# A hybrid attention and ConvFFN layer on eight cores: halves gated ahead of the root, modulation while the second transposes are read, a packed input weight, and a new order of steps

**Trace summary.** How to read it: one execution, slowest core, us unless ns; L and a number is a source line. 1 busy time by engine, 2 the same in 40 slices (tenths; PEclk the granted TensorE clock), 3 DMA queues, 4 the chain that set the end, 5 groups by cost and what they waited for, 6 DMA issues and landing times.

```text
span 450.9 us, 7506 instructions; the slowest of 8 cores (446.2 to 450.9 us)
## 1 busy us (share of the span) xinstructions
PE 357.6 (79%) x2698; PEld 193.2 (43%) x2698; DVE 211.3 (47%) x351; ACT 191.7 (43%) x344; POOL 109.9 (24%) x148
## 2 busy tenths in 40 slices
PE   0131997599959897777889366999799999999994
PEld 0121353355525453334434133666455555444441
DVE  1113125613335534535425946776577777422332
ACT  4320026624646644646763325454344555322111
POOL 8200122002424431111110205356432333300000
PEclk9996789589999998699999887988889999999998
DMA  7999999999999799997500892099997000011112
GB/s 167 199 170 159 150 258 210 187 241 222 153 198 158 118 150 153 167 174 113 92 1 1 131 201 43 1 149 161 172 173 140 2 0 1 0 48 47 49 52 88
DMA packets 19684, 55.24 MB, mean 123 GB/s; under 512 B 1824, under 2 KB 8384, under 8 KB 17728
## 3 DMA queue, kind: packets, MB, share of 16 engines
q0 software_dynamic: 13840, 43.11, 57.9%
q1 hardware_dynamic: 5808, 11.65, 8.8%
HBM read 88.94 MB, written 5.78 MB: 210 GB/s over the span
## 4 chain that ended last, share of the span: by engine, by line
PE 62%; DMA 15%; DVE 9%; issue 6%; ACT 6%; POOL 2%; DVEq 0%; ACTq 0%; POOLq 0%
PE pp L701 14%; PE pp L719 12%; PE pp L521 11%; PE pp L706 9%; DMA wka<-w_a 9%; DMA wm<-w_mod 5%; PE pp L766 4%; PE pp L698 3%; PE pp L513 2%; DVE ytmp L1036 2%; PE pp L684 2%; PE pp L640 1%; PE pp L570 1%; ACT yjunk L871 1%; DVE h2T L1021 1%
## 5 line engine op out<-in xcount | busy, mean ns | idle before, releaser
L701 PE MATMUL pp<-h2T,wu 128*128 128x512 bf16 x272 | 68.6, 398 | 2.8 <-DVE ta L1076 2.8
L941 ACT ACTIVATE PT<-pp 128x516 bf16<-128x516 f32 (+5 forms) x52 | 41.7, 813 | 43.1 <-PE pp L640 16.6
L902 ACT ACTIVATE ta<-pp,cst_s 128x772 f32<-128x772 f32 x34 | 33.8, 995 | 56.9 <-PE pp L706 56.9
L513 PE MATMUL pp<-identb,xn 128*128 128x128 bf16 x128 | 13.5, 275 | 49.1 <-DVE xn L1018 44.4
L706 PE MATMUL pp<-h2T,wu 128*128 128x260 bf16 (+1 forms) x352 | 49.2, 292 | 4.0 <-DVE h2T L1214 4.0
L1073 DVE SCALAR_TENSOR_TENSOR ta<-pp,cst_s,ta 128x771 f32<-128x771 f32 x34 | 34.7, 1021 | 27.1 <-ACT ta L902 27.1
L1334 POOL TENSOR_TENSOR aTb<-ta,ta 128x772 bf16<-128x772 f32 x17 | 31.0, 1822 | 65.8 <-DVE ta L1076 65.8
L719 PE MATMUL pp<-wd,aTb 128*128 128x512 bf16 x204 | 46.1, 379 | 0.9 <-POOL aTb L1334 0.9
L706 PEld LDWEIGHTS pp<-h2T,wu 128*128 128x128 bf16 x352 | 36.2, 103 | 18.9 <-issue 7.2
L701 PEld LDWEIGHTS pp<-h2T,wu 128*128 128x128 bf16 x272 | 27.6, 102 | 31.0 <-issue 11.0
L1076 DVE SCALAR_TENSOR_TENSOR ta<-pp,cst_s,ta 128x771 f32<-128x771 f32 x34 | 34.7, 1021 | 3.5
(11 more groups left out here) (203 smaller groups left out, 580.8 us busy)
## 6 DMA issues: line engine op xcount, KB each, us to landing
wm<-w_mod POOLq DMA_DIRECT2D x12, 1024.0 KB, 24.2
wu<-w_up POOLq DMA_DIRECT2D x22, 512.0 KB, 13.9
wd<-w_down POOLq DMA_DIRECT2D x11, 512.0 KB, 20.5
HB<-nabias POOLq DMA_DIRECT2D x4, 580.5 KB, 12.5
xP<-xp SPq DMA_DIRECT2D x4, 512.0 KB, 12.6
xws<-xw POOLq DMA_DIRECT2D x4, 512.0 KB, 61.4
wo<-w_out POOLq DMA_DIRECT2D x1, 2048.0 KB, 17.1
Gbc<-gsc SPq DMA_DIRECT2D x2, 1024.0 KB, 14.1
```

Of the source, the lines that this page charges most:

```text
L513: ins = pe.e.transpose(out=psb[BANKS[st][0]][:, kc * 128:kc * 128 + p], in_=xn[i % 2][0:p, kc * 128:(kc + 1) * 128], identity=identb[0:p, ...
L701: pe.e.matmul(ps[b], lhsT=w[:, kc, gv, :], rhs=h2T[:, kc, 0:512], start=(kc == 0), stop=(kc == 7))
L902: act.e.activation(out=t_, in_=pu, func=AF.Identity, bias=cbT[:, ch:ch + 1], scale=cwT[:, ch, 1:2]).then_inc(act_ffn.h, act_ffn.tick(("mid ...
L941: act.e.activation(out=PT[u % 4][:, :, 0:width], in_=src, func=AF.Exp).then_inc(act_attn.h, act_attn.tick(("exp", u)))
```

**Timings so far.**

| quantity | value |
| --- | --- |
| device time, median of 3 runs | 459.69 us (458.81 to 461.82) |
| span of the profiled execution, slowest core (core 3) | 450.9 us |
| spans of all cores | 446.2 to 450.9 us |
| TensorE busy | 357.6 us (79%) |
| VectorE, ScalarE, GpSimd busy | 211.3, 191.7, 109.9 us |
| mean granted TensorE clock, by core | 0.913 to 0.932 |
| DMA, mean | 123 GB/s, 55.24 MB in 19684 packets |
| loading and first norms, TensorE busy 7.96 of the first 46 us | first projection starts at 46.08 us |
| up projection with sample columns, 279 to 391 us | TensorE busy 109.18 us |
| down projection, 391 to 447 us | TensorE busy 52.61 us |
| TensorE matmul and VectorE reading PSUM for a gated row (L1036) | 379 to 408 ns for 512 columns; 1.29 us for 1024 |

**Task.**

```python
def rmsnorm(x, g):
    xf = x.astype(jnp.float32)
    var = jnp.mean(xf * xf, axis=-1, keepdims=True)
    return (xf * lax.rsqrt(var + EPS)).astype(x.dtype) * g

def adaln(cond, w_mod, b_mod):
    m = (jax.nn.silu(cond) @ w_mod + b_mod)[:, None, :]
    return jnp.split(m, 6, axis=-1)

def modulate(h, shift, scale):
    return h * (1 + scale) + shift

def merge_heads(oa, ob, g_a, g_b, w_out):
    return jnp.concatenate([rmsnorm(oa, g_a), rmsnorm(ob, g_b)], axis=-1) @ w_out

def conv_ffn(h, w_up, conv_w, conv_b, w_down):
    u = h @ w_up
    up = jnp.pad(u, ((0, 0), (1, 1), (0, 0)))
    u = up[:, :-2] * conv_w[0] + up[:, 1:-1] * conv_w[1] + up[:, 2:] * conv_w[2] + conv_b
    gate, val = jnp.split(u, 2, axis=-1)
    return (jax.nn.silu(gate) * val) @ w_down

# in reference(), for the sample rows
        sh1, sc1, gt1, sh2, sc2, gt2 = adaln(c, w_mod[l], b_mod[l])
        h = modulate(rmsnorm(xs, g_mix_pre[l]), sh1, sc1)
        qa, ka, va, qb, kb, vb = project(h, w_in[l])
        qb = rope_2d(qb).reshape(Bs, T, KV_B, G_B, HEAD_DIM)
        kb = rope_2d(kb)
        oa = neighborhood_attn(qa, ka, va, cache_a_k[:, l], cache_a_v[:, l], rpb_a[l])
        ob = window_attn(qb, kb, vb, cache_b_k[:, l], cache_b_v[:, l], sink_b[l])
        xs = xs + gt1 * rmsnorm(merge_heads(oa, ob, g_grp_a[l], g_grp_b[l], w_out[l]), g_mix_post[l])
        h = modulate(rmsnorm(xs, g_ffn_pre[l]), sh2, sc2)
        xs = xs + gt2 * rmsnorm(conv_ffn(h, w_up[l], conv_w[l], conv_b[l], w_down[l]), g_ffn_post[l])
```

**Patch.**

- Each post-norm tile is handled in halves of 512 columns: as a half of wo or dn is ready, ScalarE sums its squares and VectorE multiplies it by the gate into SBUF; after the root, one VectorE operation scales by it and adds x. The halves of wo use banks 6 and 7.
- For the two sample tiles, the second transposes are read out of PSUM with scale and shift applied, four blocks of 128 by VectorE and four by ScalarE, each block signalled by itself; the halo columns get two small operations (m2H). m2O and its flag multiplies are gone.
- The sample's output projection starts with its second four chunks (woA), which need group gn 4 alone; the first four follow gn 5.
- w_in is packed on the host so that each partition reads one contiguous run; bytes and casts are the same.
- The order of steps is a written list; loads are steps of it (ld), w_mod tiles 8 and 9 now go ahead of w_out; evictions are assigned by a list; norms 6 to 9 get four xn buffers instead of sharing two; the middle and taps of uP are steps of their own (um, ut).
- quick(n) is False for every n, so the division of each attention pair stays with VectorE out of PSUM and the branches on quick are not taken.

```diff
-    ("w_a", [3, D, 512]), ("w_qb", [D, 512]), ("w_kv", [D, 256]),
+    ("w_a", [3, 128, 4096]), ("w_qb", [128, 4096]), ("w_kv", [128, 2048]),
...
+def quick(n):
+
+    return n < 0
+
+
+ORDER = """
+ns.0 tp.0 ns.1 ns.2 tp.1 ns.3 tp.2 tp.3 ld.mod.4 cm.0 cm.3 ld.mod.5 cm.2 cm.1 mod.0 K.0 K.1 K.2 kv.0 kv.1 kv.2 qa.0 KT.0 K.3 kv.3 qa.1 KT.1 qa.2 KT.2
+KT.3 V.0 nq.4 nq.5 nl.4 nl.5 nx.4 nq.6 V.1 qa.3 nq.7 nx.5 nl.6 nx.6 nl.7 tp.4 V.2 tp.5 V.3 nx.7 nq.8 nq.9 tp.6 tp.7 nl.8 nl.9 nx.8 nx.9 tp.8 tp.9
+mod.1 kaW.0.0 kaW.0.1 kaW.1.0 kaW.1.1 kaW.2.0 kaW.2.1 kaW.3.0 kaW.3.1 ld.mod.8 qaO.0 gt.4 qaO.1 gt.5 ld.mod.9 qaO.2 qaO.3 qk.0 vaW.0 qk.1 ld.swm ld.wo
+qk.2 pv.0 fin.0 vaW.1 qk.3 fin.1 qk.4 pv.1 fin.2 qb.0 pv.2 qb.1 pv.3 fin.3 vaW.2 kbW.0 kbW.1 qk.5 qk.6 pv.4 fin.4 qb.2 gn.0 qk.7 qk.8 pv.5 pv.6 fin.5
+qb.3 fin.6 qbO.0 cm.8 pv.7 qk.9 pv.8 ld.mod.10 qk.10 fin.7 qbO.1 qk.11 fin.8 vaW.3 pv.9 gn.1 vaW.4 fin.9 cm.9 ld.mod.7 qk.12 fin.10 pv.10 qbO.2 pv.11
+fin.11 qbO.3 qk.13 qk.14 pv.12 fin.12 gn.2 gt.10 pv.13 ld.mod.6 qk.15 fin.13 vaW.5 qk.16 qk.17 pv.14 ld.up.0 vbW ld.hb.1 vx cm.7 pv.15 ld.mod.11
+fin.14 fin.15 ld.hb.0 wo.0.0 ld.up.1 qk.18 pv.16 wo.0.1 qk.19 pv.17 yg.0.0 ys.0 qk.20 pv.18 yg.0.1 yy.0 qk.21 pv.19 fin.16 ld.up.2 wo.1.0 qk.22 gn.3
+pv.20 nl.10 wo.1.1 pv.21 yg.1.0 yg.1.1 ys.1 qk.23 ld.up.3 nx.10 qk.24 pv.22 qk.25 yy.1 ld.up.4 fin.17 ld.up.5 pv.23 t2.0 qk.26 gt.11 pv.24 nl.11 nx.11
...
...
+pv.45 qk.48 pv.46 fin.22 qk.49 qk.50 pv.47 pv.48 qk.51 pv.49 pv.50 pv.51 fin.23 uP.0 um.0 gn.5 woA.4.0 woA.4.1 woA.5.0 woA.5.1 ut.0 wo.4.0 wo.4.1
+yg.4.0 ys.4 wh wo.5.0 yg.4.1 wo.5.1 yy.4 nq.14 h1 yg.5.0 nl.14 ys.5 nx.14 uP.1 yg.5.1 um.1 h2 t2.4 yy.5 nq.15 t2.6 ut.1 uP.2 nl.15 nx.15 um.2 uP.3 m2H
+um.3 ut.2 uP.4 um.4 t2.5 ut.3 uP.5 uP.6 um.5 ut.4 um.6 ut.5 ut.6 um.7 uP.7 uP.8 ut.7 um.8 uP.9 um.9 ut.8 ut.9
+"""
+
...
+    s = [step(x) for x in ORDER.split()]
     s += [("si", g) for g in range(LEAD)]
...
+UP_BANKS = [6, 7, 6, 7, 2, 3, 6, 7, 2, 3]
...
-            b = (2 * (st[1] - 4 if st[1] >= 4 else 3) + st[2],)
+            b = (6 + st[2],)
+        elif k == "woA":
+            b = (2 * (st[1] - 4) + st[2],)
+        elif k == "uP":
+            b = (UP_BANKS[st[1]],)
         elif k == "wh":
             b = (5,)
         elif k == "t2" and st[1] >= 4:
-            b = ({4: 4, 6: 0, 5: 1}[st[1]],)
+            b = (4,) if st[1] == 6 else (0, 1)
...
+EV_ACT = set(step(x) for x in """
+K.0 K.1 KT.0 KT.3 V.0 V.2 kaW.0.0 kaW.0.1 kaW.2.1 kv.2 kv.3 qa.0 qa.1 qa.2 qaO.0 qaO.1 qaO.2 qaO.3 qb.0 qb.1 qb.3 t2.2 tp.0 tp.1 tp.3 tp.4 tp.5 tp.6
+tp.8 vaW.3 vbW
+""".split())
...
-MOD_NEXT = {4: 8, 8: 10, 10: 6, 5: 9, 9: 7, 7: 11}
-NORM_SUM = {5: "dve", 7: "dve", 9: "dve", 10: "dve", 11: "dve", 12: "dve", 13: "dve", 14: "dve", 15: "act"}
+MOD_AFTER = {4: ("cm", 2), 8: ("gt", 4), 10: ("cm", 8), 6: ("gt", 10), 5: ("cm", 3), 9: ("gt", 5), 7: ("cm", 9), 11: ("cm", 7)}
+NORM_SUM = {5: "dve", 7: "dve", 9: "dve", 10: "dve", 11: "dve", 12: "dve", 13: "dve", 14: "act", 15: "act"}
+H2_ACT = {4: (0, 1, 2, 3), 5: (0, 1, 2, 3)}
...
+    px_ = Arena(nc, R2 + 23904, a.pos)
+    xn4 = [px_.take("xq%d" % i, [128, D], BF16) for i in range(4)]
...
+                first = st == ("uC", 2 * LEAD)
+                if first:
+                    pe.wait_ge(dve_norm, "h2H")
+                    for eng, sem_ in (("act", act_norm), ("dve", dve_norm)):
+                        if h2_last(4, eng) is not None:
+                            pe.wait_ge(sem_, ("h2", 4, h2_last(4, eng)))
                 lo, dst = (512, ps[b + 1][:, 0:NH2 - 512]) if k == "uC" else (514, ps[b][:, 0:NO])
                 for kc in range(8):
+                    if first:
+                        pe.wait_ge(act_norm if kc in H2_ACT[5] else dve_norm, ("h2", 5, kc))
                     ins = pe.e.matmul(dst, lhsT=w[:, kc, gv, :], rhs=h2T[:, kc, lo:NH2], start=(kc == 0), stop=(kc == 7))
...
-            elif k == "wo":
+            elif k in ("wo", "woA"):
                 y, hf = st[1], st[2]
                 pe.wait_ge(l_wo, "all")
-                pe.wait_ge(dve_attn, ("otn", 2 + y // 2 if y < 4 else 5))
-                for c in range(8):
+                pe.wait_ge(dve_attn, ("otn", 2 + y // 2 if y < 4 else 4 if k == "woA" else 5))
+                order = range(8) if y < 4 else range(4, 8) if k == "woA" else range(4)
+                for c in order:
                     if y < 4:
                         o_ = OTnP[:, c, y * 128:(y + 1) * 128]
                     else:
                         o_ = OTnO[:, c, 1 + 128 * (y - 4):129 + 128 * (y - 4)]
-                    ins = pe.e.matmul(ps[BANKS[st][0]][:, :], lhsT=o_, rhs=wo[:, c, hf * 512:(hf + 1) * 512], start=(c == 0), stop=(c == 7))
-                ins.then_inc(pe_wo.h, pe_wo.tick((y, hf)))
+                    ins = pe.e.matmul(ps[BANKS[st][0]][:, :], lhsT=o_, rhs=wo[:, c, hf * 512:(hf + 1) * 512], start=(c == (0 if y < 4 else 4)), stop=(c == (7 if y < 4 else 3)))
+                if k == "wo":
+                    ins.then_inc(pe_wo.h, pe_wo.tick((y, hf)))
...
+        def y_square(y, hf):
+            act.wait_ge(pe_wo if y < 7 else pe_down, (y, hf))
+            if hf == 0:
+                act.wait_ge(dve_y, ("yg", y, 0))
+                if y in PRIOR:
+                    act.wait_ge(dve_y, ("x", PRIOR[y], 1) if PRIOR[y] > 6 else ("x", PRIOR[y]))
+            act.e.activation(out=yjunk[:, hf * 512:(hf + 1) * 512] if y < 7 else fyjunk[hf][:], in_=y_bank(y, hf), func=AF.Square,
+                             accum_out=smY[:, y % 4, hf:hf + 1]).then_inc(act_y.h, act_y.tick(("ysq", y, hf)))
+
         def y_stats(y):
-            act.wait_ge(pe_wo, (y, 1))
-            if y >= 4:
-                act.wait_ge(dve_y, ("yst", PRIOR[y]))
-            act.e.activation(out=yjunk[:], in_=y_wide(y), func=AF.Square, accum_out=smY[:, y % 4, 0:1]).then_inc(act_y.h, act_y.tick(("ysq", y)))
-            act.wait_ge(act_y, ("ysq", y))
-            y_root(y, smY[:, y % 4, 0:1], epsb[:, 0:1])
-
-        def last_stats(y, hf):
-            sm = smY[:, y % 4, :]
-            act.wait_ge(pe_down, (y, hf))
-            act.wait_ge(dve_y, ("yst", PRIOR[y]))
-            act.e.activation(out=fyjunk[hf][:], in_=y_banks(y)[hf], func=AF.Square,
-                             accum_out=sm[:, hf:hf + 1]).then_inc(act_y.h, act_y.tick(("ysq", y, hf)))
-            if hf == 1:
-                act.wait_ge(dve_y, ("half", y))
-                act.wait_ge(act_y, ("ysq", y, 1))
-                y_root(y, sm[:, 1:2], sm[:, 2:3])
+            y_square(y, 1)
+            act.wait_ge(dve_y, ("half", y))
+            act.wait_ge(act_y, ("ysq", y, 1))
+            y_root(y, smY[:, y % 4, 1:2], smY[:, y % 4, 2:3])
+
+        def mod_evict(y):
+            act.wait_ge(pe_tp, ("t2", y))
+            act.wait_ge(dve_norm, "h2P")
+            c0 = h2col(y)
+            for kc in H2_ACT[y]:
+                act.e.activation(out=h2T[:, kc, c0:c0 + 128], in_=h2_src(y, kc), func=AF.Identity,
+                                 bias=AB[:, 1, 1, 2 * kc + 1:2 * kc + 2],
+                                 scale=AB[:, 1, 0, 2 * kc + 1:2 * kc + 2]).then_inc(act_norm.h, act_norm.tick(("h2", y, kc)))
...
-        def gated_row(y):
-            rows_, p, rr = y_rows(y)
-            yt = ytmp[y % 2 if y > 1 else 0]
-            dve.wait_ge(l_gate[0], "all")
-            dve.wait_ge(act_y, ("yrs", y))
+        def gate_row(y, hf):
+            which, rr = (0, y_rows(y)[2]) if y < 7 else (1, y_rows(y - 7)[2])
+            sl = slice(hf * 512, (hf + 1) * 512)
+            dve.wait_ge(l_gate[which], "all")
             if y == 3:
                 dve.wait_ge(s_g[1], "all")
-            dve.e.scalar_tensor_tensor(out=yt[:], in0=y_wide(y), scalar=smY[:, y % 4, 3:4], in1=Gbc[:, rr, :], op0=ALU.mult,
-                                       op1=ALU.mult).then_inc(dve_y.h, dve_y.tick(("yst", y)))
-            dve.wait_ge(dve_y, ("yst", y))
-            dve.e.tensor_tensor(out=rows_, in0=rows_, in1=yt[:], op=ALU.add).then_inc(dve_y.h, dve_y.tick(("x", y)))
-
-        def post_norm(y, hf, yt):
-            rows_, p, rr = y_rows(y - 7)
-            which = 1
-            sm = smY[0:p, y % 4, :]
-            if hf == 0:
-                dve.wait_ge(act_y, ("ysq", y, 0))
-                dve.e.tensor_scalar(out=sm[:, 2:3], in0=sm[:, 0:1], scalar1=1.0 / D, scalar2=EPS, op0=ALU.mult,
-                                    op1=ALU.add).then_inc(dve_y.h, dve_y.tick(("half", y)))
-                return
-            dve.wait_ge(l_gate[which], "all")
+            dve.wait_ge(pe_wo if y < 7 else pe_down, (y, hf))
+            if hf == 1:
+                sum_half(y)
+                dve.wait_ge(act_y, ("ysq", y, 1))
+            dve.e.tensor_tensor(out=y_tmp(y)[:, sl], in0=y_bank(y, hf), in1=Gbc[:, rr, sl],
+                                op=ALU.mult).then_inc(dve_y.h, dve_y.tick(("yg", y, hf)))
+
+        def sum_half(y):
+            sm = smY[:, y % 4, :]
+            dve.wait_ge(act_y, ("ysq", y, 0))
```

(117 more changed lines are left out.)

183 lines of the change are left out of this document (81 added, 102 removed), and 5 rows, old and new, of the table s.

**Effect.** Run time went down by 3.8%.

The changed kernel takes 442.57 us (median of 4 runs, 441.54 to 448.9) against 459.41 us (4 runs): a ratio of 0.962, 95% interval 0.958 to 0.966. Some executions of either kernel were disturbed and ran longer; ratios and intervals here, and the times given for the kernel before in the experiments, leave them out, while the other medians are of all executions. The profiled execution took 441.54 us. The traces show less than the medians do: the slowest core's span is 450.9 us before and 440.5 us after.

A forecast was written before the change was run, and what follows sets the result against it. TensorE was taken to bound the kernel from the first projection on, leaving only mid-kernel idle time to gain: 4 + 4.5 + 6 + 7 + 0.5 = 22 us, less a fifth, about 18 us, giving 442 us, range 432 to 453 us.

The forecast's parts named there:

- the gate: TensorE's two waits on the gated row, 4.7 us each: gating ahead of the root should remove 6 of 9.4 us.
- the end of the output projection: 230 to 279 us, TensorE idle 15.9 us: half the projection ahead of the last group norm, 7 us in all.
- Modulation while reading: Last part of 230 to 279 us: modulation, flag multiplies, copy and gaps, some 7 us, shrink to about 2.
- Front of the projections: 70 to 92 us: more xn buffers and woven projections take back 4 us of TensorE's idle 8; packing counts nothing.
- The wrong step: Attention stage: the 4.5 us wait for w_mod tile 8 should vanish, as it is issued ahead of w_out.
- The end: End of the last tile, after the wide projections: a gain of 0.5 us.
- The allowance and the sum: Whole kernel: terms sum to 22 us; a fifth lost to in-order waits and lower clock leaves about 18 us.

**Why the time was forecast rightly, and which step was wrong.**

The prediction was 442 us and the kernel took 442.6 us. The mechanism was right for the gate and in the main for the end of the output projection; one term had the wrong sign, others were off in size and partly evened out, and the close hit is in part luck. Two pairs of traces of the kernel before and the changed one are compared: the first pair, and a later pair on another chip. Stage lengths are means of eight cores.

- **Main cause of the gain: two stages, one shortened by about what was forecast and one by a little more.** In the later pair the attention stage from the first output projection on went from 69.3 to 63.0 us (forecast 6 us) and the stage behind it, up to the first up-projection matmul with sample columns, from 47.1 to 38.9 us (forecast 7 us); in the first pair it was 6.9 and 8.3 us. With the gate put back behind the root, and nothing else, the attention stage was 69.3 us again, and that kernel took 0.989 of the time before. Gating ahead of the root lets VectorE empty the PSUM banks while ScalarE still takes the root, and TensorE's 9.4 us of waits on the gated row fell to 1.3 us. For the attention stage this is shown; of the 8.2 us of the stage behind it only the next item is.
- **Modulation while reading was over-sized.** The forecast let 7 us of copy, modulation and flag multiplies shrink to 2, a gain of 5 us. But TensorE had other matmuls for a part of that time and waited 4.0 us. With scale and shift alone put back in place, the stage was 3.4 us longer (42.3 against 38.9 us) and the kernel took 440.1 us instead of 437.6 us. The other 4.8 us of the stage, where 2 us were forecast, belong to what else changed there (half of the projection ahead of the last group norm, flag multiplies gone, separate taps, new order); these were not tried one by one. That the two parts add up to nearly the forecast is luck.
- **Front of the projections.** Forecast 4 us from the added norm buffers, and nothing for packing w_in. Measured 2.7 us in the later pair and 3.3 us in the first; with w_in unpacked alone the stage was 1.1 to 1.3 us longer. So packing had a part, though the first weight did not come sooner, and 1.4 to 2.2 us are left for buffers and order, which were not tried apart.
- **The wrong step: 4.5 us of waiting for tile 8 of w_mod were to vanish, as it is issued ahead of w_out.** The wait left and larger ones took its place. In the first pair, on core 2, the 2 x 256 KB of gate bias on SyncE's queue, issued 2.6 us ahead of tile 8, took 23.4 us to land instead of about 8 us, and TensorE waited 20.1 us; over the cores this wait was 3.7 to 20.3 us, with another 3.0 and 10.4 us on the rotary table on two of them. The stage from window keys to the first output projection did not shorten by 4.5 us but grew, by 1.4 us in the later pair and by 8.9 us in the first. With the gate bias loaded earlier and tiles 8 and 9 behind w_out the kernel took 427.8 us against 437.6 us for the changed one on that chip: 9.8 us net had been given back here, though a wait on tile 8 of 4.4 to 6.4 us is in it again. Each of the two mends alone left a wait of up to 5.9 or 15.5 us.
- **It could be seen in the trace of before, on other cores.** The forecast read the waits of the slowest core alone. Two of the eight cores had no wait for tile 8 at all, but one of 6.8 and 8.2 us on the rotary table, which left 2.8 and 0.9 us ahead of the 2 MB of w_out and took 23.6 and 23.5 us to land; on the six others it landed in 8.5 to 12.7 us.
- **Where it shows: in the slowest core.** In the later pair the mean span fell from 444.6 to 427.4 us, 17.2 us, and the slowest only from 446.6 to 435.7 us, 10.9 us. All cores run the same program, but how long the gate bias takes differs from core to core, from 8 to 24 us in the two traces of the changed kernel. A short lead over tile 8 mostly goes with a late landing (1.7 to 2.6 us of lead: 21.8 to 23.6 us on five cores), but it does not decide alone: 3.2 us once gave 24.2 us and once 11.0 us, and 4.4 us once 22.6 us.
- **The end.** Half a microsecond was forecast for the last tile; from the last matmul to VectorE's last addition it was 4.2 us before and 3.1 us after, on every core.
- **The allowance and the sum.** The forecast took a fifth, 4 us, off its sum of 22 us for new waits and a lower clock. The new waits cost 9.8 us of the slowest core on one chip. The clock did not fall: in the up projection with sample columns it was 0.93 before and 0.99 after in the first pair, and 0.97 and 0.99 in the later one (mean of the cores). This stretch became 4.1 us shorter in the first pair and 0.1 us in the later one, so that it is the change's doing is not shown. In the later pair the parts (2.7 + 6.3 + 8.2 + 1.1 - 1.4 us) make 16.9 of the 17.2 us by which the mean span fell, near the 18 us forecast, but the slowest core, which sets the time, had only 10.9 us of it.
- **What stays open.** The medians of the first pair differ by 16.8 us, the slowest spans of its two traces by 10.4 us (10.9 us in the later pair). The kernel before's profiled execution was faster than its timed ones there; what the rest of the 16.8 us is no trace here shows, and a gain of 10.4 us would have given 449 us, inside the forecast range but 7 us from its middle value. Nor does any run show why a small load is held up on one core and not on another with the same lead.

The Trainium skill, page "DMA: Bandwidth & Descriptors", section "Issuing engines are not separate DMA queues", says that DMAs of the sync and gpsimd engines run on the same 16 DMA engines and interleave whichever engine started them. By that rule a small load of SyncE's is not safe from GpSimd's megabytes: the traces agree, with 8.0 to 9.4 us to landing for the gate bias on all eight cores when the next large load is issued some 13 us behind it, and 8 to 24 us when one follows within 1.7 to 5.1 us. "Queues, rings and completion order" on that page of the Trainium skill has each DMA engine take turns between queues by whole packets; that fits a small load that moves but is slowed, which is as far as these runs test it.

**What to carry to other kernels.**

Before a large load is moved earlier, list the small loads that are under way at that time and what waits on them: the wait taken away may come back on another load. Read the waits of every core before, not those of the slowest alone: here two cores showed the collision already. Here each mend alone only uncovered the next wait, and both together gave 9.8 us. And look at the span of every core: a gain that is 17 us on the mean core and 11 us on the slowest says that something which varies from core to core has become the limit.

**What the runs showed of the hardware.**

- The rotary table (514 KB) landed in 8.2 to 18.6 us with both load orders mended (w_out, the next large load, 3.8 to 5.8 us behind it), and in 15.1 to 37.5 us with w_mod tiles 8 and 9 right behind it, over the cores of one chip.
- Stage lengths of one program differ between traces: the up projection with sample columns of the kernel before took 106.0 us in one, at a granted clock of 0.93, and 101.8 us in another, at 0.97; that of the changed kernel took 101.9 and 101.7 us, both at 0.99. A gain in a stretch that the change didn't touch wants a pair of traces from one chip.
- The down projection took 57.8 us in all ten traces (mean of the cores): what the load order disturbs ahead of it doesn't reach it.
